# Layer boundary of a two-layer decoder trunk: transposing half-normalised rows and splitting the first two projection units by row tile

## The edit

Between the layers VectorE works by tiles: it adds and takes statistics for both halves of tile 0, then for tile 1. It computes the scale (1/deviation) and a shift (minus mean times scale); ScalarE applies both to ACC in place, so ACC holds the normalised rows without the norm's weights. These are what TensorE transposes, eight blocks per tile into two banks of the tile's own (2 and 3, then 6 and 7). After the transpose the norm's weight and bias are one number per partition; they are applied by the copies into XT, four instructions of 128 columns each on ScalarE and on VectorE. They come from a new small load, ln_cols. VectorE writes X itself (weight and bias applied) after those copies, in four passes of 1024 columns, and the load of the next rowp waits for that.

Units 0 and 1 of the projection are computed by tiles, in both layers: columns of tile 0, unit 0 for tile 0, columns of tile 1, unit 1 for tile 0, unit 0 for tile 1, unit 1 for tile 1. The same number of columns is streamed in matmuls of 128 rows instead of 256. The last layer keeps its old norm, with the adds and statistics in the new order.

```diff
--- before.py
+++ after.py
@@ -50,6 +50,7 @@
 ]
 UNITS = [max(g[1] // 256, 1) for g in GROUPS_IN]
 FIRST = {g[0]: sum(UNITS[:i]) for i, g in enumerate(GROUPS_IN)}
+FIRST_BANK = (2, 6)
 YORDER = (0, 3, 2, 1)
 
 
@@ -105,6 +106,8 @@
         cst = sb("cst", CSTS)
         misc = sb("misc", 5632)
         last_pair2 = sb("last_pair2", 1, I32)
+        ln_cols = sb("ln_cols", 2 * KD)[:, :].rearrange("p (s k) -> p s k", s=2)
+        shift = sb("shift", NT)[:, :]
 
         def view(t, at, *dims):
             n = 1
@@ -274,6 +277,9 @@
         in_experts = sem("in_experts")
         mixers_open = sem("mixers_open")
         x2_ready = sem("x2_ready")
+        ln_cols_loaded = sem("ln_cols_loaded")
+        scale_set = sem("scale_set")
+        normed = sem("normed")
         out_stored = sem("out_stored")
         sp_held = sem("sp_held")
         pool_held = sem("pool_held")
@@ -411,6 +417,8 @@
                         sp.wait_ge(proj_done, sum(UNITS[:gi - 1]))
                         load_in(l, gi)
                     if gi == 2:
+                        if l:
+                            sp.wait_ge(x2_ready, NT * l)
                         sp.dma_start(rowp[:, 0:NORMS], rows_in[l][0:NORMS].partition_broadcast(P)).then_inc(rows_loaded, 16)
                         sp.dma_start(rowp[:, NORMS:], rows_in[l][2 * NORMS:ROWS].partition_broadcast(P))\
                           .then_inc(rows_loaded, 16)
@@ -437,6 +445,9 @@
                 sp.wait_ge(x1_ready, NT)
                 sp.dma_start(rowp[:, 0:NORMS], rows_in[l][NORMS:2 * NORMS].partition_broadcast(P))\
                   .then_inc(S.norm2_loaded, 16)
+                if l + 1 < layers:
+                    sp.dma_start(ln_cols, rows_in[l][NORMS:2 * NORMS].rearrange("(s q k) -> q s k", s=2, k=KD))\
+                      .then_inc(ln_cols_loaded, 16)
                 sp.wait_ge(sh_done, 2)
                 load_down(0, 0)
                 sp.wait_ge(rounds_ready, 1)
@@ -644,24 +655,51 @@
                 if l:
                     pe.wait_ge(mixers_open, l)
                 base = pe.snap(before_dp)
-                for u in range(4):
+
+                def first_columns(t):
+
                     if l:
-                        pe.wait_ge(x2_ready, NT * (l - 1) + u // 2 + 1)
+                        pe.wait_ge(normed, NT * (l - 1) + t + 1)
                     else:
-                        pe.wait_ge(x_loaded[u // 2], 16)
-                    transpose_x(u)
+                        pe.wait_ge(x_loaded[t], 16)
+                    src = (ACCv if l else Xv).rearrange("p t (q k) -> p t k q", k=KD)
+                    for k in range(KD):
+                        mm = pe.transpose(ps[FIRST_BANK[t] + k // 4][:, (k % 4) * P:(k % 4 + 1) * P],
+                                          src[:, t, k, :], ident)
+                        if k % 4 == 3:
+                            mm.then_inc(xt_done, 1)
+
+                def unit_of_tile(u, t):
+
+                    gi = (0, 1)[u]
+                    n = GROUPS_IN[gi][1]
+                    pe.wait_ge(in_loaded[gi], l * (8 * len(GROUPS_IN)) + 16)
+                    w = view(stage, 4096 * gi, KD, n)
+                    for m in range(min(2, n // P)):
+                        for k in range(KD):
+                            mm = pe.matmul(ps[u][:, m * T + t * P:m * T + (t + 1) * P], w[:, k, m * P:(m + 1) * P],
+                                           XT3[:, k, t * P:(t + 1) * P], start=(k == 0), stop=(k == KD - 1))
+                    return mm
+
+                first_columns(0)
+                pe.wait_ge(xt_read, 2)
+                unit_of_tile(0, 0)
+                first_columns(1)
+                unit_of_tile(1, 0)
                 pe.wait_ge(xt_read, 4)
-
-                u = 0
+                unit_of_tile(0, 1).then_inc(proj_done, 1)
+                unit_of_tile(1, 1).then_inc(proj_done, 1)
+                u = 2
                 count = [0, 0]
                 for gi, (name, n, chan) in enumerate(GROUPS_IN):
                     b = gi % 2
                     count[b] += 16
+                    if gi == 0:
+                        continue
                     pe.wait_ge(in_loaded[b], l * (8 * len(GROUPS_IN)) + count[b])
                     w = view(stage, 4096 * b, KD, n)
-                    for h in range(UNITS[gi]):
-                        if u >= 2:
-                            pe.wait_ge(proj_read, u - 1)
+                    for h in range(1 if gi == 1 else 0, UNITS[gi]):
+                        pe.wait_ge(proj_read, u - 1)
                         bank = ps[u % 2]
                         if chan:
                             for m in range(min(2, n // P)):
@@ -907,16 +945,24 @@
                 if l:
                     act.wait_ge(mixers_open, l)
                 base = act.snap(before_dp)
-                def xt_half(n0):
-
-                    for t in range(NT):
-                        act.wait_ge(xt_done, n0 + 2 * t + 1)
-                        if n0 + t:
-                            act.wait_ge(xt_read, n0 + 2 * t)
-                        copy(XT3[:, 0:4, t * P:(t + 1) * P],
-                             ps[0].rearrange("p (k t) -> p k t", k=4)).then_inc(xt_read, 1)
-
-                xt_half(0)
+                for t in range(NT):
+                    ts = slice(t * P, (t + 1) * P)
+                    if l:
+                        done = loop_sems[l - 1]
+                        act.wait_ge(done.rms_in, 6 + t)
+                        act.activation(rstd[:, t:t + 1], rstd[:, t:t + 1], ACT.Sqrt).then_inc(done.rms_out, 1)
+                        act.wait_ge(scale_set, NT * (l - 1) + t + 1)
+                        act.activation(ACCv[:, t, :], ACCv[:, t, :], ACT.Identity, bias=shift[:, t:t + 1],
+                                       scale=rstd[:, t:t + 1]).then_inc(normed, 1)
+                        act.wait_ge(ln_cols_loaded, 16 * l)
+                        act.wait_ge(xt_done, 2 * t + 1)
+                        for k in range(4):
+                            ins = act.activation(XT3[:, k, ts], ps[FIRST_BANK[t]][:, k * P:(k + 1) * P], ACT.Identity,
+                                                 bias=ln_cols[:, 1, k:k + 1], scale=ln_cols[:, 0, k:k + 1])
+                        ins.then_inc(xt_read, 1)
+                    else:
+                        act.wait_ge(xt_done, 2 * t + 1)
+                        copy(XT3[:, 0:4, ts], ps[FIRST_BANK[t]].rearrange("p (k t) -> p k t", k=4)).then_inc(xt_read, 1)
                 act.wait_ge(cols_loaded, (l + 1) * 16)
                 act.wait_ge(proj_done, 1)
                 link(act.activation(z, ps[0][:, 0:T], ACT.Identity, bias=colp[:, COL["bias"]]))
@@ -1130,9 +1176,10 @@
                 pair(last, 0)
                 pair(last, 1, final=True)
                 act.activation(spare, ones[:, 0:1], ACT.Sqrt)
-                for t in range(NT):
-                    act.wait_ge(S.rms_in, 6 + t)
-                    act.activation(rstd[:, t:t + 1], rstd[:, t:t + 1], ACT.Sqrt).then_inc(S.rms_out, 1)
+                if l + 1 == layers:
+                    for t in range(NT):
+                        act.wait_ge(S.rms_in, 6 + t)
+                        act.activation(rstd[:, t:t + 1], rstd[:, t:t + 1], ACT.Sqrt).then_inc(S.rms_out, 1)
                 act.reg_add(before_dp, before_dp, pairs2)
 
 
@@ -1167,11 +1214,15 @@
 
                 link(dve.bn_stats(bst[:, t, h, :], src[:, t, h * 512:(h + 1) * 512]))
 
-            def layer_norm(t, src, n):
+            def variance(t):
 
                 link(dve.bn_aggr(bag[:, t, :], bst[:, t, :, :].rearrange("p n s -> p (n s)")))
                 link(dve.tensor_scalar(rstd[:, t:t + 1], bag[:, t, 1:2], EPS, None, ALU.add))
                 dve.sem_inc(S.rms_in, 1)
+
+            def layer_norm(t, src, n):
+
+                variance(t)
                 link(dve.scalar_tensor_tensor(src[:, t, :], src[:, t, :], bag[:, t, 0:1], rowp[:, 0:D],
                                               ALU.subtract, ALU.mult))
                 dve.wait_ge(S.rms_out, n)
@@ -1183,20 +1234,27 @@
                 S = loop_sems[l]
                 if l:
                     dve.wait_ge(mixers_open, l)
+                for t in range(NT):
+                    ts = slice(t * P, (t + 1) * P)
+                    bank = ps[FIRST_BANK[t] + 1]
+                    dve.wait_ge(xt_done, 2 * t + 2)
+                    if l:
+                        for k in range(4):
+                            ins = dve.tensor_scalar(XT3[:, 4 + k, ts], bank[:, k * P:(k + 1) * P],
+                                                    ln_cols[:, 0, 4 + k:5 + k], ln_cols[:, 1, 4 + k:5 + k],
+                                                    ALU.mult, ALU.add)
+                        ins.then_inc(xt_read, 1)
+                    else:
+                        dve.tensor_copy(XT3[:, 4:8, ts], bank.rearrange("p (k t) -> p k t", k=4)).then_inc(xt_read, 1)
                 link(dve.memset(mvx[:, :, :, DH:DH + 1], 1.0))
```

(42 more changed lines are left out.)

## What the kernel has to compute

```python
def layer_norm(x, g, b):
    xf = x.astype(jnp.float32)
    mu = xf.mean(-1, keepdims=True)
    var = jnp.mean(jnp.square(xf - mu), -1, keepdims=True)
    y = (xf - mu) * lax.rsqrt(var + LN_EPS) * g.astype(jnp.float32) + b.astype(jnp.float32)
    return y.astype(x.dtype)

def reference(x, ...):
    for l in range(DEPTH):              # DEPTH = 2
        y = token_mixer(x, w_in[l], ...)          # begins with h = x @ w_in[l]
        x = layer_norm(ALPHA * x + y, ln1_g[l], ln1_b[l])
        y = moe(x, router_w[l], ...)              # 64 experts, top 8, one shared expert
        x = layer_norm(ALPHA * x + y, ln2_g[l], ln2_b[l])
    return x
```

## Baseline

| | |
|---|---|
| median of 3 runs | 1427.39 us (1426.43 to 1427.78) |
| the profiled execution's own time | 1425.53 us |
| its span | 1423.7 us |
| PE busy | 1384.5 us (97%) |
| DVE busy | 598.7 us (42%) |
| ACT busy | 284.1 us (20%) |
| chain that ended last | PE 96%, DVE 3%, DMA 0% |
| mean granted TensorE clock | 0.983 of full |
| DVE, 128x512 add to ACC (L1150) | 682 ns each |
| DVE, statistics of 128x512 (L1168) | 694 ns each |
| DVE, pass over 128x1024 (L1175, L1179) | 1284 ns each |
| ACT, copy of 128x512 (L901) | 598 ns each |

### Profiler output for the unedited kernel

One profiled execution on the slowest core, in us unless ns is written; L12 is line 12 of the kernel. 1 busy time (PEld: TensorE's weight loads), 2 busy tenths in 40 slices (PEclk: granted clock), 3 DMA queues, 4 the chain that ended last, 5 costly groups with the idle time before them and its releaser, 6 DMA issues.

```text
span 1423.7 us, 20035 instructions
## 1 busy us (share of the span) xinstructions
PE 1384.5 (97%) x7220; PEld 730.4 (51%) x7220; DVE 598.7 (42%) x1348; ACT 284.1 (20%) x548; POOL 0.2 (0%) x4
## 2 busy tenths in 40 slices
PE   8999999999999999999799999999999999999995
PEld 7646544554444445544376565545544444455442
DVE  3346553334334333433634455533343343334335
ACT  3233211111111111111132332111111111111111
POOL 0000000000000000000000000000000000000000
PEclk9999999999999999999899979999999999999998
DMA  6642749999999999999256327499999999999991
GB/s 271 245 154 77 301 166 367 405 401 401 394 398 403 395 403 402 402 398 400 106 190 235 119 86 276 165 374 402 401 403 395 405 400 399 404 403 399 395 401 49
DMA packets 94659, 455.22 MB, mean 320 GB/s; under 512 B 5792, under 2 KB 6176, under 8 KB 75040
## 3 DMA queue, kind: packets, MB, share of 16 engines
q1 hardware_dynamic: 94624, 454.76, 81.1%
HBM read 453.68 MB, written 1.05 MB: 319 GB/s over the span
## 4 chain that ended last, share of the span: by engine, by line
PE 96%; DVE 3%; issue 0%; ACT 0%; DMA 0%; DVEq 0%; SPq 0%
PE ps L836 31%; PE ps L776 12%; PE ps L873 8%; PE ps L674 8%; PE psA L873 8%; PE psA L793 7%; PE ps L670 6%; PE psA L705 4%; PE ps L793 2%; PE psA L720 2%; PE psA L853 2%; PE ps L500 1%; PE ps L502 1%; PE ps L501 1%; PE psA L801 1%; PE ps L490 1%
## 5 line engine op out<-in xcount | busy, mean ns | idle before, releaser
L836 PE MATMUL ps<-wbuf,misc 128*64 128x512 f32 x2048 | 450.4, 592 | 0.0
L836 PEld LDWEIGHTS ps<-wbuf,misc 128*64 128x64 f32 x2048 | 146.8, 137 | 292.8 <-issue 292.8
L1589 DVE SCALAR_TENSOR_TENSOR misc<-misc,ps 128x256 f32<-128x256 f32 x64 | 30.8, 481 | 385.8 <-ACT misc L1105 385.8
L776 PEld LDWEIGHTS ps<-misc,stage 128*128 128x128 bf16 x1632 | 168.9, 145 | 35.6 <-issue 34.1
L776 PE MATMUL ps<-misc,stage 128*128 128x256 bf16 (+1 forms) x1632 | 183.3, 269 | 0.1
L1150 DVE TENSOR_TENSOR ACC<-ACC,psA 128x512 f32<-128x512 f32 x192 | 125.6, 682 | 2.9
L873 PE MATMUL ps<-wbuf,misc 128*64 128x512 f32 x512 | 124.0, 605 | 0.0
L873 PE MATMUL psA<-wbuf,misc 128*64 128x512 f32 x512 | 120.7, 592 | 0.0
L793 PE MATMUL psA<-Y,SelT 128*128 128x512 f32 x384 | 116.2, 411 | 0.0
L674 PE MATMUL ps<-stage,XT 128*128 128x512 f32 x256 | 114.4, 602 | 0.0
L1105 ACT ACTIVATE misc<-ps 128x256 f32<-128x256 f32 x64 | 24.6, 385 | 410.9 <-PE ps L836 410.9
(11 more groups left out here) (238 smaller groups left out, 1005.7 us busy)
## 6 DMA issues: line engine op xcount, KB each, us to landing
wbuf<-in_exp_w_gate SPq DMA_DIRECT2D x128, 1024.0 KB, 10.5
wbuf<-in_exp_w_up SPq DMA_DIRECT2D x128, 1024.0 KB, 15.9
wbuf<-in_exp_w_down SPq DMA_DIRECT2D x64, 2048.0 KB, 13.9
stage<-in_w_in SPq DMA_DIRECT2D x12, 2048.0 KB, 7.4
stage<-in_w_out SPq DMA_DIRECT2D x4, 2048.0 KB, 8.6
rowp<-in_rows SPq DMA_DIRECT2D x4, 1024.0 KB, 6.6
stage<-in_w_in SPq DMA_DIRECT2D x2, 1024.0 KB, 5.4
wbuf<-in_sh_w_gate SPq DMA_DIRECT2D x2, 1024.0 KB, 4.8
```

Of the source, the lines that this page charges most:

```text
L776: mm = pe.matmul(ps[1 + at // 512][:, at % 512:at % 512 + n], xs[i // NT][:, i % NT, k, :], Sel[:, i % NT, e0:e0 + es, :], start=(i == 0), ...
L836: mm = pe.matmul(ps[0][64 * e:64 * e + CAP, :], XG[:, k, CAP * (2 * b + e):CAP * (2 * b + e + 1)], wgu[b][:, e, :, k, :], start=(k == 0), ...
L1589: dve.scalar_tensor_tensor(Hh, HS, gslot, ps[0][:, F:2 * F], ALU.mult, ALU.mult)\
```

## Measured

Change in run time: -0.21%.

The change took 1423.82 us (median of 10 executions, 1422.06 to 1424.97) against 1426.93 us for the kernel before (median of 10 executions): ratio 0.9979, 95% interval 0.997 to 0.9989, so about 3.1 us faster. The profiled execution took 1422.06 us, with a span of 1420.3 us (before: 1425.53 us, span 1423.7).

What follows compares the result with a forecast made beforehand. TensorE, idle behind VectorE's norm at the boundary, was taken as the chain (PE 96%): -5 there, +1.7 in layer 0, +0.1 at the end, sum -3.2; with an earlier clock 3.4 us less, 1424.0 us, range 1421.0 to 1427.3.

Steps and rivals of the forecast that it cites:

- Tile 0's statistics 2.8 us earlier: Layer boundary: without one tile's add and statistics (2.8 us), tile 0's statistics end near 699.6 us, ScalarE's pass 702.1, transposes 703.8.
- Unit 0 of tile 0 starts 10.7 us after the scatter: Layer boundary: VectorE, still on tile 1, copies its half of tile 0 only at about 705.8 us.
- Half clock at first, full clock about 6 us after continuous matmuls begin: Layer boundary: full clock at 712 to 717 us, unit 1 ends at 720 to 722.7, gaining 3.5 to 6 us, say 5.
- Splitting alone costs little: Projection units 0 and 1: a 128-column float32 instruction takes 0.11 us, half a 256-column one.
- Layer 0 loses 1.7 us: Start of layer 0: half of unit 0, 1.7 us, now comes after unit 1's weights land at 13.2 us.
- The end of the program 0.1 us longer: End of the last layer: the same VectorE work in another order, about 0.1 us more.
- The four passes that write X fall into VectorE's idle time: Layer boundary: VectorE's four passes writing X fall into its idle time; no term in the sum.
- The strongest way to the other side: Boundary: half clock through unit 1's first tile, 96 short instructions at 0.13 us; with layer 0's loss 1428.5 us; slower 0.08.

## Afterwards

### Why the prediction was right

The main cause of the measured gain (1426.93 to 1423.82 us, ratio 0.9979) is the layer boundary, where TensorE waits less for the norm: from the last pair's scatter (the matmuls that bring the last experts' results back to their rows) of layer 0 to the start of projection unit 2 of layer 1 the kernel before takes 30.9 and 30.6 us in two profiles, the change 24.8 and 24.9. That is 5.9 us less. Of it 2.0 us are lost at the start of layer 0 (unit 2 starts at 22.5 and 22.4 us instead of 20.2 and 20.7) and 0.3 us at the end of the program. The sum, 3.6 us less, is the difference of the profiled spans (1423.7 and 1423.8 against 1420.3 and 1420.0).

In the first pair of profiles, 6.1 us at the boundary, nearly all of it is the earlier start of the projection: its first matmul comes 11.7 us after the scatter instead of 17.5. From there to unit 2 it is 13.1 us against 13.4, although the transposes of tile 1 (1.05 us) and the shorter instructions (0.4 us) now lie in it; what pays for them is the clock, at half for 3.0 us of this stretch instead of 6.1, which is worth 1.5 us.

Which part of the change gives the 5.9 us was measured part by part, against the mean of 30.8 us. With the new norm and whole units (units 0 and 1 computed on all 256 rows at once) the boundary takes 27.97 us, 2.8 us less; with the old norm and split units (units 0 and 1 by tiles) 29.26 us, 1.5 us less (in that run three memsets, 0.9 us, still stood ahead of VectorE's copy); both together give 5.9, which is 1.6 us more than the two added. Each part is held back without the other: with the new norm alone TensorE gets tile 0's rows 3.6 us earlier but then stands idle for 2.6 us until tile 1 is normalised and 1.5 us for its copies, and works at half clock for 5.5 us after that; with the split alone it could work on tile 0, but VectorE copies its half of tile 0 only after the whole norm of tile 1, 3.1 us of waiting. In time, the new norm with whole units took 0.9983 of before (0.9969 to 0.9996), the split with the old norm 1.0008 (0.9998 to 1.0018).

The forecast was 1424.0 us, 3.4 us below the 1427.39 us then known, and 1423.82 was measured, 3.1 us below 1426.93. That the two times agree within 0.2 us is in part luck: against the forecast's terms the boundary gave 0.9 us more, the start and the end took 0.5 us more, and the kernel before came out 0.46 us lower over ten executions than over the first three.

Step by step:

- *Tile 0's statistics 2.8 us earlier, ScalarE's pass over its rows done 7.0 us after the scatter, the transposes 8.7 us after it.* It held: the statistics are aggregated 4.3 us after the scatter (7.0 before, so 2.7 less), the pass is done 6.8 us after it, and the transposes begin at once (10.4 before) and end 8.8 us after it.
- *Unit 0 of tile 0 starts 10.7 us after the scatter, since VectorE is held by tile 1.* The reason was right, the size short by about 1.0 us: it starts 11.7 us after. The forecast gave the copies into XT no price of their own; four of 128 columns take 1.50 us on ScalarE and 1.37 on VectorE, where one 512-column copy took 0.60 and 0.69. ScalarE's four copies also stand ahead of the root of tile 1, which VectorE waits for (0.71 us) before it makes its own copies.
- *Half clock at first, full clock about 6 us after continuous matmuls begin; gain 3.5 to 6 us, say 5.* What missed here is the moment of full clock. TensorE's last matmul was 4.0 us back when the transposes began, and the granted clock was 0.50, as expected. Full clock came 3.0 and 3.2 us after unit 0's first matmul in the change's two profiles, where the kernel before needed 6.1 and 5.5. So only unit 0 of tile 0 was done at half clock, and the gain is 5.9, at the upper edge of the range. With the same boundary it came after 3.9 us where only layer 0 had whole units and after 2.9 where layer 0 began as before, with the new norm and whole units in both layers after 5.5, and with the old norm and split units after 4.3; what sets the moment was not isolated. The whole half-clock stretch at the boundary lasts 17.1 us in both profiles of the kernel before, 13.7 with either part alone, and 10.2 in all four profiles with both parts. The Trainium skill, page "TensorE: Matmul & The Clock Gate", section "Part 1: The HAM clock gate (the "warmup" mystery)", says that one kernel's count of matmuls at the low clock varies from run to run. The traces agree as far as they go: the two profiles of the kernel before differ by 0.6 us in this moment, those of the change by 0.2.
- *Splitting alone costs little, 0.11 us per 128-column instruction.* It held: the last 80 take 9.0 us, 0.112 each, where 0.107 would be half of a 256-column one; 0.4 us in all.
- *Layer 0 loses 1.7 us, because half of unit 0 comes after unit 1's weights land at 13.2 us.* Measured: 2.0 us. The term is there: the 16 instructions of unit 0 for tile 1 take 1.8 us behind that point. What the forecast left out is the clock. The change begins layer 0 at half clock: its first 16 matmul instructions of 128 columns take 3.5 us, twice what the later ones do. By the pace, and by the first clock record of each trace, full clock comes at 7.9 to 8.7 us in the three profiles whose layer 0 is transposed in the old way, and at 13.3 to 14.4 us in the five that transpose it in the new way; why was not isolated. With split units this hides ahead of the landing of unit 1's weights (unit 1's weight loads into TensorE begin at 13.4 us, in the kernel before at 13.2). With whole units and the new transposes it does not hide: unit 2 then starts at 21.85 us, and only 0.6 us is won back. With layer 0 begun as before in everything it starts at 20.79 us.
- *The end of the program 0.1 us longer.* Measured 0.3. In the old order the second of two adds in a row starts 0.60 us after the first; in the new one an add and its statistics alternate, 0.7 to 0.8 us from one start to the next. That fits the 0.3 us, but was not isolated.
- *The four passes that write X fall into VectorE's idle time.* They end at 728.4 us, ahead of VectorE's next work for the projection's first gates, and TensorE waits for nothing there.
- *The strongest way to the other side, 1428.5 us: half clock until unit 1's first tile is done, and 0.13 us per short instruction.* Neither came: full clock was there when unit 0 of tile 0 ended, and a short instruction took 0.112 us. Worked out again from the forecast's own terms this way leaves about 1.3 us of the gain and comes to about 1427.9 us, not 1428.5 (an estimate).

The prediction did not speak of the half-clock stretches in the token mixers. A stretch of 17.1 us lies in exactly one of the two layers in each of the eight profiles, and it makes that layer's body about 7.8 us longer. In the first pair of profiles it lies in layer 1 before and in layer 0 after, so a reader who compares layer 0 alone would find the change 10 us slower, and in layer 1 alone 14 us faster. Summed over both bodies it cancels: 1355.6 and 1355.5 us before, 1355.7 and 1355.4 with the change. It is no part of the gain in these profiles. Not every execution seems to have it: two of the change's 22 timed executions took 1414.81 and 1415.00 us at a mean granted clock of 0.991, against 1421.8 us at 0.985 in the profiled one of the same set. As an estimate, 0.006 of 1420 us, twice, is 17 us less at half clock, the length of the long stretch. Of the 52 timed beside the runs, the kernel before has one such execution in each of two sets (1419.41 and 1419.64 us, at 0.989).

What stays open: what decides in which layer the long stretch falls. Two profiles of the kernel before have it in layer 1, two of the change in layer 0, and the change with layer 0 begun as before also has it in layer 0, although that layer's token mixer is then instruction for instruction that of the kernel before. The other three, whose layer 0 is transposed in the new way, have it in layer 1. So the order of work in layer 0 does not decide it. Open is also whether it pays to leave layer 0 as it was: in the profile that saves 2 us (span 1418.2 us), but the timed executions of that kernel gave 1423.68 us, ratio 0.9978 (0.996 to 0.9995), against 0.9979 and 0.9973 for the change. At an equal mean clock of 0.985 its executions took 1419.6 and 1420.0 us, those of the change 1421.8 to 1423.2, which speaks for the 2 us; but eight of its twelve lie at 1423.0 us and above, with granted clocks of 0.982 to 0.984, and no trace shows where their half clock lies.

### What to carry to other kernels

Where a matrix engine waits for a norm in row tiles, two things have to be done together: let each tile leave the norm as early as it can (statistics by tile, the weights applied after the transpose), and give the engine a unit of work that needs that tile alone. Either one by itself gave a quarter to a half of the 5.9 us here. Do it only at the place where the engine waits for the norm: where it waits for weights from memory, as in layer 0, the same order puts work behind the landing of the weights (2.0 us here). And compare two profiles stretch by stretch from common instructions, before a shift of 10 us is put down to the change.

### What the runs showed of the hardware

- **Half clock without idle time.** The first 10 us of the long stretch in the token mixer find TensorE busy throughout, with float32 matmuls of 64 columns: in the change, 130 to 140 us at a granted clock of 0.50 with 10.0 us busy. It was busy before the fall too: 10.0 us of the 10 from 119 to 129 us, at full clock. What makes the clock fall there is not shown.

```profile
130.00:134.00 4.00, 4.00 (x20) 4.00 (x20) 2.35 (x5) 3.86 (x5) 0.00 (x0) 0.50 0.67 271
134.00:140.00 6.00, 6.00 (x30) 6.00 (x31) 3.57 (x6) 1.31 (x3) 0.00 (x0) 0.50 0.00 0
```

- **Small copies out of PSUM.** Four 128-column instructions with a scale and a bias per partition take 1.50 us on ScalarE and 1.37 us on VectorE, against 0.60 and 0.69 us for one plain copy of 512 columns. How much of this is the splitting and how much the scale and bias, no run separates.
